# Value products of two attention stages in plain float32, with the transposed probabilities stationary

**Profiler page.** How to read it: one execution, slowest core, us unless ns; L and a number is a source line. 1 busy time by engine, 2 the same in 40 slices (tenths; PEclk the granted TensorE clock), 3 DMA queues, 4 the chain that set the end, 5 groups by cost and what they waited for, 6 DMA issues and landing times.

```text
span 2973.1 us, 42867 instructions
## 1 busy us (share of the span) xinstructions
PE 2829.1 (95%) x15248; PEld 2379.6 (80%) x15248; DVE 1760.2 (59%) x3125; ACT 1175.2 (40%) x2142; POOL 1341.9 (45%) x962
## 2 busy tenths in 40 slices
PE   7999998899999999999999999999999978889999
PEld 6688958777888878888888788987878776678877
DVE  3799937538666651313057478981224939978861
ACT  3311166334222221314023457771323536767750
POOL 2233124464777777663255234335342534333235
PEclk9999997899999999999999999999999989999999
DMA  3123143332222126443855442404426753131223
GB/s 137 67 95 135 66 117 76 114 128 78 85 86 77 52 77 214 128 142 124 150 199 176 137 112 62 123 22 163 145 101 228 220 149 78 50 79 36 85 85 128
DMA packets 224370, 336.30 MB, mean 113 GB/s; under 512 B 81910, under 2 KB 152438, under 8 KB 223686
## 3 DMA queue, kind: packets, MB, share of 16 engines
q1 hardware_dynamic: 200790, 289.88, 32.5%
q10 hardware_dynamic: 22192, 39.98, 3.7%
q0 software_dynamic: 1216, 4.20, 0.5%
HBM read 235.20 MB, written 98.81 MB: 112 GB/s over the span
## 4 chain that ended last, share of the span: by engine, by line
PE 84%; DVE 6%; issue 3%; ACT 3%; DMA 2%; POOL 1%; SPq 1%; DVEq 0%; POOLq 0%; ACTq 0%; PEldq 0%
PE psum L737 16%; PE psum L2936 14%; PE psum L2568 8%; PE psum L3287 8%; PE psum L444 7%; PE psum L1275 4%; PE psum L1306 4%; PE psum L1286 4%; PE psum L530 3%; PE psum L984 2%; PE psum L1573 2%; PE psum L962 1%; PE psum L973 1%; PE psum L2243 1%; PE psum L2033 1%
## 5 line engine op out<-in xcount | busy, mean ns | idle before, releaser
L737 PE MATMUL psum<-parts_even,parts_ffn 128*128 128x512 f32 (+1 forms) x1344 | 287.4, 375 | 0.0
L2936 PE MATMUL psum<-parts_ffn 128*128 128x512 f32 x1152 | 273.9, 392 | 3.2 <-issue 2.3
L737 PE MATMUL psum<-parts_odd 128*128 128x496 f32 (+1 forms) x1344 | 268.5, 360 | 7.1 <-POOL parts_odd L652 6.2
L737 PEld LDWEIGHTS psum<-parts_even,parts_ffn 128*128 128x128 f32 x1344 | 238.5, 188 | 44.5
L737 PEld LDWEIGHTS psum<-parts_odd 128*128 128x128 f32 x1344 | 226.3, 191 | 42.2 <-POOL parts_odd L652 6.5
L2936 PEld LDWEIGHTS psum<-parts_ffn 128*128 128x128 f32 x1152 | 217.1, 189 | 50.8 <-issue 2.5
L444 PE MATMUL psum<-parts_mixer 128*128 128x512 f32 x912 | 210.8, 392 | 0.3 <-DVE parts_mixer L287 0.3
L444 PEld LDWEIGHTS psum<-parts_mixer 128*128 128x128 f32 x912 | 171.0, 188 | 35.9 <-DVE parts_mixer L287 0.5
L2311 DVE TENSOR_SCALAR_CACHE_REDUCE choose_flags<-arena,choose_bits 128x384 uint8<-128x384 f32 (+2 forms) x198 | 174.3, 942 | 1.2
L3287 PE MATMUL psum<-parts_ffn 128*128 128x512 f32 x720 | 167.3, 389 | 2.9 <-DVE arena L3093 1.6
L2936 PE MATMUL psum<-up_t,parts_ffn 128*128 128x512 f32 x684 | 168.7, 394 | 0.0
(11 more groups left out here) (423 smaller groups left out, 6480.7 us busy)
## 6 DMA issues: line engine op xcount, KB each, us to landing
arena<-ffn_down_k SPq DMA_DIRECT2D x44, 512.0 KB, 3.7
arena<-x SPq DMA_DIRECT2D x8, 2048.0 KB, 10.2
x<-arena SPq DMA_DIRECT2D x24, 512.0 KB, 3.9
arena<-w_in_e SPq DMA_DIRECT2D x24, 512.0 KB, 4.8
e_tokens<-arena ACTq DMA_DIRECT2D x24, 512.0 KB, 3.2
arena<-w_in_o SPq DMA_DIRECT2D x24, 496.0 KB, 5.9
arena<-ffn_up_b SPq DMA_DIRECT2D x11, 1024.0 KB, 4.9
up_raw_two<-ffn_up_b SPq DMA_DIRECT2D x11, 1024.0 KB, 4.9
```

The lines of the kernel that those rows point to most:

```text
L737: last = pe.matmul(self.bank(t, n), self.hT[:, a, k, t * P:(t + 1) * P], w, start=(k, a, b) == (0, 0, 0), stop=(k, a) == (KT - 1, 1))
L2936: last = pe.matmul(self.core.psum[:, bank, :], slot[:, a, k, :], operand[b][:, k, :], start=opens and (k, a, b) == (0, 0, 0), stop=(k, a) ...
```

**Old kernel.**

- time, median of three (lowest, highest): 2982.47 us (2982.1, 2986.9)
- profiled execution, its own time: 2974.82 us
- span of the profile: 2973.1 us
- PE busy: 2829.1 us (95%)
- DVE busy: 1760.2 us (59%)
- ACT busy: 1175.2 us (40%)
- POOL busy: 1341.9 us (45%)
- PE's share of the chain that ended last: 84%

**Computes.**

```python
def attend_blocks(q, k, v, scale):
    ...
    def one(qi):
        s = jnp.einsum('bqhgd,bkhd->bhgqk', qi, k).astype(jnp.float32) * scale
        p = jax.nn.softmax(s, axis=-1).astype(v.dtype)
        return jnp.einsum('bhgqk,bkhd->bqhgd', p, v)
```

**Modification.** The values are kept in plain float32 and are not split. ScalarE copies the first four transposed blocks of a tile to a plain float32 buffer, VectorE the last four. For each tile by itself, eight float32 matmuls have a transposed block of probabilities as the stationary operand and the 64 columns of values as the moving one; the result lies one query per partition, and VectorE scales and gates it straight from PSUM. The fold, the copy before it and the low parts are gone. The turned buffer has four slots of a tile. The transposes before the gated branches wait for the last tiles one by one, and the differential attention's vector work no longer waits for the scales.

```diff
-        self.pT, self.p = shared
+        self.pT, self.p = shaped(shared[2], (self.SLOTS, KT, P)), shared[1]
...
-        self.vp = own.take(2, TT, P, dtype=F32R) if self.doubled else own.take(2, 2, TT * P, dtype=F32R).rearrange("p a b (t d) -> p a b t d", d=P)
+        self.values = own.take(2, TT, P)[:, :, :, 0:dv]
...
     def part_values(self, pool, i, s):
...
-        self.part(pool, i, s, 4, self.vs[:, s], high, self.vs[:, s], low, high)
+        pool.sem_inc(self.begun, 1)
+        pool.tensor_copy(self.values[:, s], self.vs[:, s]).then_inc(self.parted[s], 2)
...
-                    if self.doubled:
-                        pairs = [(self.vp[:, s, b], 0), (self.vp[:, s, b], 1)]
...
-                    for m, (values, part) in enumerate(pairs):
-                        last = pe.matmul(ps[:, 6, 0:2 * P], values, self.pT[:, g % 2, part, b], start=(b, m) == (0, 0),
-                                         stop=(b, m) == (KT - 1, len(pairs) - 1))
...
-                    last = pe.matmul(ps[:, 7, j * self.dv:(j + 1) * self.dv], self.oT[:, here], self.fold, start=True, stop=True)
...
-        self.run(pe, lambda step: (step(scores, 0), step(turn, -2), step(attend(0), -4), step(attend(1), -5), step(back, -6)))
+        def attend(i, n):
+            s = n // TT
+            if n % TT == 0:
+                pe.wait_ge(self.parted[s], 6 * i + 7)
+            pe.wait_ge(self.finished, N * i + n + self.SLOTS - 1)
+            pe.wait_ge(self.act_out, N * i + n + 2)
+            for b in range(KT):
+                if b == KT // 2:
+                    pe.wait_ge(self.dve_out, N * i + n + 2)
+                last = pe.matmul(ps[:, 6 + n % 2, 0:self.dv], self.turned_part(n)[:, b], self.values[:, s, b], start=b == 0, stop=b == KT - 1)
+            last.then_inc(self.attended, 1)
+
+        self.run(pe, lambda step: (step(scores, 0), step(turn, -2), step(attend, -3)))
...
-        self.run(act, lambda step: (step(high, -2), step(exps, 0), step(take, -5)), self.scalar_aside)
+            act.activation(self.turned_part(n)[:, 0:4], self.turned_half(0), ACT.Copy).then_inc(self.act_out, 1)
+
+        self.run(act, lambda step: (step(take_first, -2), step(exps, 0)), self.scalar_aside)
...
-        self.run(dve, lambda step: (step(peak, 0), step(low, -2), step(inverse, -3), step(finish, -6)), self.vector_aside)
+            dve.tensor_copy(self.turned_part(n)[:, 4:8], self.turned_half(1)).then_inc(self.dve_out, 1)
...
+            dve.scalar_tensor_tensor(out=self.out_sb[:, t, columns], in0=ps[:, 6 + n % 2, 0:dv], scalar=self.inv[:, n % 4:n % 4 + 1],
+                                     in1=self.gate[:, t, columns], op0=ALU.mult, op1=ALU.mult).then_inc(self.finished, 1)
+
+        self.run(dve, lambda step: (step(peak, 0), step(take_second, -2), step(inverse, -3), step(finish, -4)), self.vector_aside)
...
-        if n == 3:
-
-            hold(pe, self.second_done)
+        if n in (2, 3):
+
+            hold(pe, [(finished, count + n - 3) for finished, count in self.second_done])
...
-                                 scales.done + prep.done + rest.weights.raw_free() + st.multiplied + gone.done, own, there, shared))
+                                 prep.done + rest.weights.raw_free() + st.multiplied + gone.done, own, there, shared))
```

More of the change, by code:

```diff
@@ L1073 @@
 class WideAttention:
-    BACK, GROUP = 6, 2
+    BACK, SLOTS = 6, 4
     def __init__(self, core, name, heads, dq, dv, q, k, v, out, loads_after, pe_after, act_after, own, raw, shared, kv_of_slot=False,
@@ L1086, in __init__ @@
         self.rounds, self.N = heads // 2, 2 * TT
-        self.G = self.N // self.GROUP
-        self.packed, self.doubled = dq == P // 2, dv == P // 2
+        self.packed = dq == P // 2
         self.scalar_aside, self.vector_aside, self.sync_aside = aside
         half = heads // 2
-        self.pT, self.p = shared
+        self.pT, self.p = shaped(shared[2], (self.SLOTS, KT, P)), shared[1]
         self.qk = own.take(3 if self.packed else 4, 2, S, dtype=F32R)
-        self.vp = own.take(2, TT, P, dtype=F32R) if self.doubled else own.take(2, 2, TT * P, dtype=F32R).rearrange("p a b (t d) -> p a b t d", d=P)
+        self.values = own.take(2, TT, P)[:, :, :, 0:dv]
         self.qs, self.ks, self.vs = own.take(2, S), own.take(2, S), raw.take(2, TT, dv)
         self.out_sb = out_sb
-        self.os_ = raw.take(2, TT, dv) if out_sb is None else None
-        self.oT, self.fold = raw.take(2 * P), raw.take(dv)
         self.nmax, self.total, self.inv = raw.take(2), raw.take(4), raw.take(4)
@@ L1102, in __init__ @@
         self.scored, self.neg_ready, self.expd, self.turned = s(f"{name}_scored"), s(f"{name}_neg_ready"), s(f"{name}_expd"), s(f"{name}_turned")
[L1103 to L1106, removed]
+        self.act_out, self.dve_out = s(f"{name}_act_out"), s(f"{name}_dve_out")
+        self.attended, self.inv_ready, self.finished = s(f"{name}_attended"), s(f"{name}_inv_ready"), s(f"{name}_finished")
+        self.loads, self.heads = [], []
         for s in range(2):
@@ L1128, in __init__ @@
             self.heads.append(at_head)
[L1129 to L1138, removed]
+        self.results_out = self.done = [(self.finished, self.SLOTS + self.N * self.rounds)]
         self.exps_done = [(self.expd, 2 + self.N * self.rounds)]
-        self.results_out = [(self.finished, 2 + self.G * self.rounds)]
     @staticmethod
     def shared_place(region):
-        return region.take(2, 2, KT * 2 * P, dtype=F32R).rearrange("p a b (k t) -> p a b k t", t=2 * P), region.take(2, S)
+        plain = region.core.placed(region.name + "_turned", region.at, WideAttention.SLOTS * S, F32)
+        return region.take(8 * S, dtype=F32R), region.take(2, S), plain
     def run(self, engine, order, aside=None):
@@ L1181, in start_gpsimd @@
             pool.sem_inc(self.parted[s], 1)
-            if self.out_sb is None:
-                pool.sem_inc(self.stage_free[s], 1)
         for s in range(2):
@@ L1195, in gpsimd @@
     def gpsimd(self, pool):
-        rounds, N, G = self.rounds, self.N, self.G
+        N = self.N
         if not self.started:
             self.start_gpsimd(pool)
[L1200 to L1208, removed]
+        with pool.Fori(0, self.rounds - 1) as i:
             for s in range(2):
@@ L1212, in gpsimd @@
                 self.part_scores(pool, i + 1, s)
-                pool.wait_ge(self.attended, G * i + G // 2 * (s + 1) + 2)
+                pool.wait_ge(self.attended, N * i + N // 2 * (s + 1) + self.SLOTS)
                 self.part_values(pool, i + 1, s)
-                store(i, s)
         if self.ahead is not None:
             self.ahead(pool)
-        for s in range(2):
-            store(rounds - 1, s)
     def part(self, pool, i, s, n, whole, high, second, low, source):
@@ L1246, in part_values @@
     def part_values(self, pool, i, s):
-        if self.doubled:
-            high, low = self.vp[:, s, :, 0:self.dv], self.vp[:, s, :, self.dv:P]
-        else:
-            high, low = self.vp[:, s, 0], self.vp[:, s, 1]
         pool.wait_ge(self.parted[s], 6 * i + 5)
-        self.part(pool, i, s, 4, self.vs[:, s], high, self.vs[:, s], low, high)
+        pool.sem_inc(self.begun, 1)
+        pool.tensor_copy(self.values[:, s], self.vs[:, s]).then_inc(self.parted[s], 2)
     def tensor(self, pe):
-        N, G, ps = self.N, self.G, self.core.psum
+        N, ps = self.N, self.core.psum
         hold(pe, self.pe_after)
         pe.sem_inc(self.turned, 4)
-        pe.sem_inc(self.attended, 2)
+        pe.sem_inc(self.attended, self.SLOTS)
         pe.sem_inc(self.expd, 2)
-        pe.sem_inc(self.backed, 1)
         def scores(i, n):
@@ L1280, in turn @@
             pe.wait_ge(self.expd, N * i + n + 3)
-            for h in range(2):
-                pe.wait_ge(self.low_out, 2 * N * i + 2 * n + h + 1)
+            for h, out in enumerate((self.act_out, self.dve_out)):
+                pe.wait_ge(out, N * i + n + 1)
                 for j in range(4):
@@ L1287, in turn @@
                 last.then_inc(self.turned, 1)
[L1289 to L1301, removed]
-                        pairs = [(self.vp[:, s, b], 0), (self.vp[:, s, b], 1)]
-                    else:
-                        pairs = [(self.vp[:, s, 0, b], 0), (self.vp[:, s, 0, b], 1), (self.vp[:, s, 1, b], 0)]
-                    for m, (values, part) in enumerate(pairs):
-                        last = pe.matmul(ps[:, 6, 0:2 * P], values, self.pT[:, g % 2, part, b], start=(b, m) == (0, 0),
-                                         stop=(b, m) == (KT - 1, len(pairs) - 1))
-                if h == 1:
-                    last.then_inc(self.attended, 1)
-            return half
@@ L1312, in back @@
[L1312 to L1322, removed]
-                    last = pe.matmul(ps[:, 7, j * self.dv:(j + 1) * self.dv], self.oT[:, here], self.fold, start=True, stop=True)
-                else:
-                    last = pe.transpose(ps[:, 7, here], self.oT[:, here], self.core.ident)
```

(62 more changed lines are left out.)

**Effect.** The edit cost 2.2% of the run time.

The changed kernel takes 3047.24 us (median of five runs, 3045.95 to 3050.26) beside 2982.47 us before: 1.022 times the time, with a 95% interval of 1.0205 to 1.0235. It is slower by 64.8 us.

What follows compares the result with a forecast made beforehand. TensorE was taken to bound both stages; value products adding 28 to 51 us, the two ends saving 2 to 4 us and waits moving under 1 us were summed to about 37 us more, 3019 us, range 3003 to 3036.

Steps and rivals of the forecast that it cites:

- TensorE bounds both stages, so the sum goes by its time: In the axial stage TensorE is busy 196.04 of 200 us, VectorE 174.23, ScalarE 151.04; TensorE's start-to-start time is summed.
- A float32 product over 64 columns is two passes with a floor set by changing the stationary block: Value products: two passes per float32 product, with a floor near 0.09 to 0.10 us per pass from changing the stationary block.
- A pass costs 0.09 to 0.101 us, so the value products go from 1.22 to between 1.44 and 1.62 us per tile: Value products on 64 tiles in two stages: 0.22 to 0.40 us more per tile, 28 to 51 us in all.
- Scores and transposes stay: In both stages each tile's scores and transposes keep their 1.02 and 0.79 us.
- The two ends save 2 to 4 us, and what the other engines lose returns nothing in the steady part: Shorter pipeline, finishing four tiles behind, not six, may save 2 to 4 us; less VectorE, ScalarE, GpSimd work returns nothing.
- Dropping the wait on the scales and splitting the wait before the gated branches move under 1 us: Two changed waits, on the scales and before the gated branches, should move the time under 1 us.
- The way to the other side: Value products: sixteen passes overlap better at 0.06 us each, 0.96 us replaces 1.22, 33 us gained, 2949 us; faster 0.09.

**Why the prediction was wrong.**

The main cause of the 64.8 us is that TensorE, which bounds both stages, has six stationary blocks more to load per tile at about 0.11 us each (the stationary block is the operand that is loaded first and stays while the other one moves): plain float32 runs each product in two passes, and each pass loads its own 128-column block (1024 weight loads and 1024 matmul records for the 512 products of a stage). By the records of an axial tile, before there were 4 for scores, 8 for transposes, 8 for values and 2 for the tile's share of the fold, 22; after there are 4, 8 and 16, 28. Six at 0.111 us are 0.67 us; the eight old passes with 256 moving columns took 0.12 us and not 0.111, which gives back 0.07, and the 0.60 us left compare with 0.615 measured per tile. When the operands of these products were rounded to fp32r, which makes them one pass each and drops what lies below that precision, the kernel took 2941.97 us, 105 us less than the changed one and 1.6% less than the kernel before.

- "TensorE bounds both stages, so the sum goes by its time": right. In the steady axial tiles PE is busy without a gap before and after, and what VectorE lost (174 to 114 us busy in 200) bought nothing there. In the latent stage VectorE did hold TensorE up before, as said below.
- "A float32 product over 64 columns is two passes with a floor set by changing the stationary block": right. With 128 moving columns instead of 64 the kernel took 3048.89 us, the same, and with 64 stationary columns instead of 128 (half of the results left out) it took 2984.06 us, and a pass fell from 0.11 to 0.06 us. The Trainium skill (TensorE: Matmul & The Clock Gate, LDWEIGHTS) has the load take time with the number of stationary columns; an estimate from its figure is 107 ns for 128 columns and 53 ns for 64. The traces agree with it, with 0.11 us for 128 columns and 0.06 for 64.
- "A pass costs 0.09 to 0.101 us, so the value products go from 1.22 to between 1.44 and 1.62 us per tile": this is the term that was mis-sized. It measured 0.11 us per pass and 1.71 us per tile. The 0.09 was the fold's 0.36 us divided by its four passes, from the start of the group to the start of the next, and the 0.101 was 0.81 us of the neighbourhood attention divided by eight in the same way. Both leave out what spills over a group's edge: the fold's first two starts are 0.06 us apart and the scores start 0.08 us after its last pass, but then take 1.02 us behind a fold and 0.93 behind value products; the neighbourhood's last pass has 0.03 us to the next group. Inside, both had the right price, 0.11 us from start to start, and so had the transposes.
- "Scores and transposes stay": right inside their groups (0.11 us between the starts of transposes and 0.23 between those of scores, before and after), but not from group to group, which is how the prediction counted. Every group of scores now follows short passes and takes 1.01 us where half of them took 0.93, and the transposes take 0.87 us to the start of the products in place of 0.79. The two add 0.12 us per tile, 15 us in all; the value products add 0.49 us, 63 us in all. The 0.12 us are again what spills over the edges: by the price inside the groups, sixteen passes of 0.112 us in place of eight of 0.12 and two of 0.11 are 0.61 us more per tile, the whole of what was measured.
- "The two ends save 2 to 4 us, and what the other engines lose returns nothing in the steady part": wrong in the latent stage. The two stages grew by 36.3 and 29.3 us where their tiles account for 78, so about 13 us came back. In the latent stage before, TensorE had waited nine times, 6.2 us in all, for the low parts that VectorE subtracts, and seven of these waits made seven steady tiles 7.2 us longer together; after the change they are gone. The prediction put this at nothing. The other 6 us or so lie at the ends of the two stages, a wait of 1.2 us on VectorE's gating among them, and were not taken apart.
- "Dropping the wait on the scales and splitting the wait before the gated branches move under 1 us": open, as no run altered them alone.
- The way to the other side, that a run of sixteen passes overlaps better and takes 0.06 us each: not with full blocks, which took 0.11. A steady 0.06 us was seen only for blocks of half the columns.

The two errors had opposite signs (about 40 us too little on the tiles, about 10 us too little given back), so the forecast of 37 us more was short of the 65 measured.

**What to carry to other kernels.**

Where TensorE bounds a stage and the moving operand is narrow, count stationary blocks loaded, not columns or products: here each 128-column block cost 0.11 us with 64 or 128 columns behind it and 0.12 with 256. A plain float32 product counts twice, so replacing a high and a low product by one float32 product saves no load, and losing the batching of two tiles under one block doubles the count (here from 8 to 16 per tile). Read the price of an instruction between two starts inside a run of its own kind: a group's length divided by its count leaves out what spills into the next group, and gave 0.09 here for 0.11. An engine with room on average can still hold up the one that bounds a stage: VectorE, busy for 172 of 200 us in the latent stage before, cost TensorE 6.2 us of waits.

**What the runs showed of the hardware that had not been expected.**

- Doubling the moving columns of a float32 product from 64 to 128 cost nothing (3048.89 us beside 3047.24).
- Halving the stationary columns halved the pass (0.11 to 0.06 us), but at each change from 128-column blocks to 64-column blocks TensorE's weight loads stood idle for 0.17 us, and of the 0.88 us expected per tile only 0.525 were gained.
- With the products in one pass each, TensorE's granted clock fell to 0.52 for 6.6 us in the latent stage after a wait of 1.7 us, and two tiles took 6.08 and 5.39 us in place of 3.15.
